# Two of the three branch products of each layer as seven half products, with the next gate's weight sums moved into them

**Profile.** How to read it: one execution, slowest core, us unless ns; L and a number is a source line. 1 busy time by engine, 2 the same in 40 slices (tenths; PEclk the granted TensorE clock), 3 DMA queues, 4 the chain that set the end, 5 groups by cost and what they waited for, 6 DMA issues and landing times.

```text
span 1536.9 us, 21475 instructions
## 1 busy us (share of the span) xinstructions
PE 1280.1 (83%) x8573; PEld 695.1 (45%) x8573; DVE 487.5 (32%) x888; ACT 203.4 (13%) x402; POOL 31.3 (2%) x90
## 2 busy tenths in 40 slices
PE   9999999995775777578999999999677558757787
PEld 5675444652342434234466654455434325424433
DVE  6676442510110111011666664344111101101126
ACT  2312000210100000000212220012110100000011
POOL 2000000000000000000100000000000000000000
PEclk9999999997898889889999999999888879888899
DMA  9643467699999999999856255768999999999990
GB/s 311 224 165 138 163 250 298 252 425 426 426 426 425 423 425 426 427 426 414 286 186 217 91 185 164 262 258 316 425 426 426 426 425 422 425 426 427 426 396 29
DMA packets 109609, 503.86 MB, mean 328 GB/s; under 512 B 15186, under 2 KB 18276, under 8 KB 59492
## 3 DMA queue, kind: packets, MB, share of 16 engines
q1 hardware_dynamic: 108948, 501.85, 81.4%
q10 hardware_dynamic: 592, 1.06, 0.2%
HBM read 501.83 MB, written 1.05 MB: 327 GB/s over the span
## 4 chain that ended last, share of the span: by engine, by line
PE 57%; DMA 38%; DVE 2%; issue 2%; SPq 1%; ACT 0%; POOL 0%; DVEq 0%; ACTq 0%; POOLq 0%
DMA ring<-in_w_down 37%; PE ps L745 16%; PE ps L1310 11%; PE ps L792 7%; PE ps L1106 5%; PE ps L703 4%; PE ps L1274 3%; PE ps L1255 2%; PE ps L719 2%; PE ps L1323 1%; SPq L538 1%; DMA ring<-in_w_in 1%; PE ps L1409 0%; PE ps L887 0%; PE ps L1024 0%
## 5 line engine op out<-in xcount | busy, mean ns | idle before, releaser
L1310 PE MATMUL ps<-ring,pads 128*32 128x512 f32 x384 | 166.7, 824 | 114.6 <-DMA ring<-in_w_down 114.6
L1310 PE MATMUL ps<-scratch,pads 128*32 128x512 f32 x512 | 166.7, 792 | 88.0 <-DMA ring<-in_w_down 88.0
L1274 PE MATMUL ps<-ring,pads 128*32 128x256 f32 x2560 | 227.0, 379 | 0.0
L1274 PEld LDWEIGHTS ps<-ring,pads 128*32 128x32 f32 x2560 | 121.7, 110 | 76.2 <-issue 11.9
L2283 DVE COPY mats<-ps 128x512 f32<-128x512 f32 x32 | 22.1, 692 | 357.7 <-PE ps L1310 357.7
L1255 PEld LDWEIGHTS ps<-pads,xT 128*128 128x128 f32 x960 | 115.5, 198 | 24.9 <-issue 24.9
L1255 PE MATMUL ps<-pads,xT 128*128 128x128 f32 x960 | 116.7, 282 | 10.1 <-issue 10.1
L1323 PE MATMUL ps<-mats,pads 128*128 128x512 f32 x256 | 118.3, 605 | 2.4 <-ACT mats L1602 2.4
L1274 PE MATMUL ps<-scratch,pads 128*32 128x256 f32 x1536 | 116.2, 379 | 0.0
L1310 PEld LDWEIGHTS ps<-ring,pads 128*32 128x32 f32 x384 | 37.5, 145 | 169.7 <-issue 125.3
L792 PE MATMUL ps<-ring,xT 128*128 128x512 f32 x256 | 112.8, 593 | 0.0
(11 more groups left out here) (334 smaller groups left out, 1269.2 us busy)
## 6 DMA issues: line engine op xcount, KB each, us to landing
ring<-in_w_up SPq DMA_DIRECT2D x128, 1024.0 KB, 25.9
scratch<-in_w_gate SPq DMA_DIRECT2D x96, 1024.0 KB, 25.7
scratch<-in_w_down SPq DMA_DIRECT2D x64, 1024.0 KB, 21.5
ring<-in_w_in SPq DMA_DIRECT2D x48, 1024.0 KB, 6.1
ring<-in_w_down SPq DMA_DIRECT2D x48, 1024.0 KB, 23.2
ring<-in_w_gate SPq DMA_DIRECT2D x32, 1024.0 KB, 25.9
x<-in_w_down SPq DMA_DIRECT2D x16, 1024.0 KB, 25.9
ring<-in_w_br SPq DMA_DIRECT2D x12, 1024.0 KB, 9.1
```

What stands on the lines that cost most here:

```text
L1274: ins = mm(ps[32 * j:32 * j + 32, 2, i * 256:i * 256 + 256], xgT[:, k, 32 * j:32 * j + 32], w[j][:, k, :], start=(k == 0), stop=(k == K - 1))
L1310: ins = mm(ps[32 * j:32 * j + 32, n, :], hT[:, cc, 32 * j:32 * j + 32], w[j][:, cc, n * 512:n * 512 + 512], start=(cc == 0), stop=(cc == 1))
```

**Starting point.**

| | before |
|---|---|
| time, median of three runs | 1537.8 us (1537.24 to 1538.93) |
| time of the profiled execution | 1538.65 us |
| its span in the profile | 1536.9 us |
| PE busy | 1280.1 us (83%) |
| DVE busy | 487.5 us (32%) |
| DMA, mean over the span | 328 GB/s |
| chain that ended last | PE 57%, DMA 38%, DVE 2% |

**Task.**

```python
merged = (jax.nn.sigmoid(gt_a) * (y_a @ wb[:SC_WIDTH])
          + jax.nn.sigmoid(gt_b) * (y_b @ wb[SC_WIDTH:SC_WIDTH + GLA_VW])
          + jax.nn.sigmoid(gt_c) * (y_c @ wb[SC_WIDTH + GLA_VW:]))
x = layer_norm(DN_ALPHA * x + merged @ w_o[i], ln1_g[i], ln1_b[i])
y_m = hier_moe(x, w_grp[i], b_grp[i], w_exp[i], b_exp[i], w_gate[i], w_up[i], w_down[i])
```

**Change tried.** It concerns the first two branches of each layer (a and c). Tokens, contracted rows and columns are each cut in two. In place of eight half products there are seven (two calls each, 14 calls in place of 16), on sums of the branch's result (`y_sums`, four operations of 128 x 256) and of its weights (`branch_weight_sum`, four of 128 x 1024, in place in the ring but for one). VectorE combines the partial products out of PSUM (`branch_out`) and merges them in quarters of 512 columns. The next gate's first two weight sums now stand within the branch. The new buffers lie in a part of scratch that takes two early loads of expert weights, so those two loads wait for the merge of branch c. The third branch of the layer is as before.

```diff
@@ -263,6 +263,10 @@
         t1_rv, t1_cx = v2(oYa, SLOT), v2(oM, SLOT)
         cx_u = v2(oM + 3584, 512)
         cx = v2(oAc, T, 512)
+        t2_branch = v2(oSt, 2, 512)
+        ys = [v2(oSt + 1024 + 256 * i, 2, 128) for i in range(4)]
+        branch_u, branch_g, branch_v = (v2(oSt + 2048 + 512 * i, 512) for i in range(3))
+        assert oSt >= slot0 + 3 * SLOT and oSt + 3584 <= slot0 + 5 * SLOT
         glrT = za[:, 0, :]
         router_sums = v2(oAc, 2 * NLG)
         wr_bias = v2(oAc + 2 * NLG, K, NLG)
@@ -336,6 +340,8 @@
         rv_full, rv_read = sem("rv_products"), sem("rv_products_read")
         cx_full, cx_read = sem("cx_products"), sem("cx_products_read")
         product_full, product_read = sem("product_full"), sem("product_read")
+        branch_full, branch_read = sem("branch_products"), sem("branch_products_read")
+        branch_ws, ys_ready = sem("branch_weight_sums"), sem("y_sums")
         sig_ready = sem("sig_ready")
         gate_summed, merged_ready = sem("gate_summed"), sem("merged_ready")
         sig_used, pgs_sig = sem("sig_used"), sem("ple_sigmoid")
@@ -459,7 +465,9 @@
                     sp.wait_ge(sig_used, 6 * L + 6)
                 elif slot == MERGED:
                     wait_full(sp, "mT1_hi", L)
-                elif slot in (EARLY + 1, EARLY + 2, EARLY + 5):
+                elif slot in (EARLY + 1, EARLY + 2):
+                    sp.wait_ge(sig_used, 6 * L + 4)
+                elif slot == EARLY + 5:
                     wait_full(sp, "ybT", L)
                 elif slot >= RING:
                     reader = unit_pos("wbr_b1" if slot == LATE else f"gate_{BRANCHES[-1]}01")
@@ -741,8 +749,9 @@
 
             def product(out, lhsT, rhs, more=False, signal=None):
 
-                for k in range(4):
-                    ins = mm(out, lhsT[:, k, :], rhs[:, k, :], start=(k == 0 and not more), stop=(k == 3),
+                last = lhsT.shape[1] - 1
+                for k in range(last + 1):
+                    ins = mm(out, lhsT[:, k, :], rhs[:, k, :], start=(k == 0 and not more), stop=(k == last),
                              skip_group_check=True)
                     if k == 0:
                         flush(ins)
@@ -1110,6 +1119,34 @@
                     if h == 1:
                         end_job(f"br_{b}{t}", ins)
 
+                def branch_in_seven(n, b):
+
+                    g = 2 * L + n
+                    w0, w1 = (unit(f"wbr_{b}{h}", L).rearrange("p (k n) -> p k n", k=4) for h in range(2))
+                    w11, w21, t3, w22 = w0[:, 0:2, :], w0[:, 2:4, :], w1[:, 0:2, :], w1[:, 2:4, :]
+                    t1, t4 = w11, w21
+                    y11, y12, y22 = yT[b][:, 0:2, 0:128], yT[b][:, 2:4, 0:128], yT[b][:, 2:4, 128:256]
+                    wait_unit(pe, f"wbr_{b}0", L)
+                    start_job(f"br_{b}0", L)
+                    product(half(f"br_{b}0", 0), y11, w11, False, branch_full)
+                    pe.wait_ge(ys_ready, 2 * g + 1)
+                    pe.wait_ge(branch_ws, 4 * g + 2)
+                    product(half(f"br_{b}0", 1), ys[1], t2_branch, False, branch_full)
+                    pe.wait_ge(branch_read, 3 * g + 1)
+                    end_job(f"br_{b}0", product(half(f"br_{b}0", 0), y12, w21, True))
+                    start_job(f"br_{b}1", L)
+                    pe.wait_ge(branch_ws, 4 * g + 3)
+                    product(half(f"br_{b}1", 0), ys[0], t1, False, branch_full)
+                    pe.wait_ge(ys_ready, 2 * g + 2)
+                    product(half(f"br_{b}1", 1), ys[2], t3, False, branch_full)
+                    wait_unit(pe, f"wbr_{b}1", L)
+                    pe.wait_ge(branch_read, 3 * g + 2)
+                    product(half(f"br_{b}1", 0), ys[3], w22, True, branch_full)
+                    pe.wait_ge(branch_ws, 4 * g + 4)
+                    pe.wait_ge(branch_read, 3 * g + 3)
+                    end_job(f"br_{b}1", product(half(f"br_{b}1", 1), y22, t4, True))
+                    pe_release(2)
+
                 def merged_transposes(t):
 
                     pe.wait_ge(merged_ready, 2 * L + t + 1)
@@ -1130,13 +1167,15 @@
                         once(pe, "ya_ready", L)
                     else:
                         wait_read(pe, {"b": "ybT", "c": "yc"}[b], L)
-                    branch(b, 0, 0)
-                    branch(b, 0, 1)
-                    branch(b, 1, 0)
-                    if n == len(BRANCHES) - 1:
+                    if n < len(BRANCHES) - 1:
+                        branch_in_seven(n, b)
+                    else:
+                        branch(b, 0, 0)
+                        branch(b, 0, 1)
+                        branch(b, 1, 0)
                         merged_transposes(0)
-                    branch(b, 1, 1)
-                    pe_release(2)
+                        branch(b, 1, 1)
+                        pe_release(2)
                     if b == "a":
                         yb_transposes()
 
@@ -2049,6 +2088,88 @@
                 def wait_product(n, i):
                     dve.wait_ge(product_full, 5 * (3 * L + n) + i)
 
+                def branch_weight_sum(n, b, i):
+
+                    w0, w1 = (unit(f"wbr_{b}{h}", L).rearrange("p (k n) -> p k n", k=4) for h in range(2))
+                    w11, w21, w12, w22 = w0[:, 0:2, :], w0[:, 2:4, :], w1[:, 0:2, :], w1[:, 2:4, :]
+                    if i == 0:
+                        wait_unit(dve, f"wbr_{b}1", L)
+                        ins = dve.tensor_tensor(w12, w22, w12, ALU.subtract)
+                    elif i == 1:
+                        wait_unit(dve, f"wbr_{b}0", L)
+                        ins = dve.tensor_tensor(t2_branch, w12, w11, ALU.add)
+                    elif i == 2:
+                        ins = dve.tensor_tensor(w11, w22, t2_branch, ALU.subtract)
+                    else:
+                        ins = dve.tensor_tensor(w21, w21, t2_branch, ALU.subtract)
+                    ins.then_inc(branch_ws, 1)
+                    dve.wait_ge(branch_ws, 4 * (2 * L + n) + i + 1)
+
+                def y_sums(n, b):
+
+                    y11, y12 = yT[b][:, 0:2, 0:128], yT[b][:, 2:4, 0:128]
+                    y21, y22 = yT[b][:, 0:2, 128:256], yT[b][:, 2:4, 128:256]
+                    if b == "a":
+                        once(dve, "ya_ready", L)
+                    else:
+                        wait_read(dve, "yc", L)
+                    link(dve.tensor_tensor(ys[0], y21, y22, ALU.add))
+                    dve.tensor_tensor(ys[1], ys[0], y11, ALU.subtract).then_inc(ys_ready, 1)
+                    dve.wait_ge(ys_ready, 2 * (2 * L + n) + 1)
+                    dve.tensor_tensor(ys[2], y11, y21, ALU.subtract)
+                    dve.tensor_tensor(ys[3], y12, ys[1], ALU.subtract).then_inc(ys_ready, 1)
+
+                def branch_out(n, b):
+
+                    g = 2 * L + n
+                    pa, pb = half(f"br_{b}0", 0), half(f"br_{b}0", 1)
+                    pc, pd = half(f"br_{b}1", 0), half(f"br_{b}1", 1)
+
+                    def arrived(i):
+                        dve.wait_ge(branch_full, 5 * g + i)
+
+                    def taken(i, ins):
+                        ins.then_inc(branch_read, 1)
+                        dve.wait_ge(branch_read, 3 * g + i)
+
+                    def merge(t, h, value, of=None):
+                        out, sg = merged[:, t, 512 * h:512 * h + 512], sig[:, t, h, :]
+                        ins = dve.tensor_tensor(out if n == 0 else sg, sg, value, ALU.mult)
+                        if of is None:
+                            link(ins)
+                        else:
+                            done(of, ins)
+                            wait_read(dve, of, L)
+                        if n > 0:
+                            link(dve.tensor_tensor(out, out, sg, ALU.add))
+
+                    arrived(1)
+                    taken(1, dve.tensor_copy(branch_u, pa))
+                    branch_weight_sum(n, b, 2)
+                    arrived(2)
+                    link(dve.tensor_tensor(branch_u, branch_u, pb, ALU.add))
+                    weight_sum(n + 1, BRANCHES[n + 1], 0)
+                    wait_full(dve, f"br_{b}0", L)
+                    branch_weight_sum(n, b, 3)
+                    arrived(3)
+                    taken(2, dve.tensor_tensor(branch_g, branch_u, pc, ALU.add))
+                    arrived(4)
+                    taken(3, dve.tensor_tensor(branch_g, branch_g, pd, ALU.add))
+                    weight_sum(n + 1, BRANCHES[n + 1], 1)
+                    dve.wait_ge(sig_ready, 2 * (3 * L + n) + 2)
+                    merge(0, 0, pa, f"br_{b}0")
+                    merge(1, 1, branch_g)
+                    arrived(5)
+                    link(dve.tensor_tensor(branch_v, branch_u, pc, ALU.add))
+                    merge(0, 1, branch_v)
+                    alone_inc(sig_used)
+                    wait_full(dve, f"br_{b}1", L)
+                    ins = dve.tensor_tensor(branch_u, branch_u, pd, ALU.add)
```

(35 more changed lines are left out.)

**Estimate beforehand.** TensorE was taken to set the pace where the change acts. Per layer 3.43 - 0.5 - 0.8 = 2.1 us, 4.3 us for both layers, gave 1533.5 us, range 1531.0 to 1537.0.

**After the run.**

| | before | after |
|---|---|---|
| time, median of 12 runs each | 1538.06 us (1536.19 to 1540.28) | 1534.95 us (1534.27 to 1537.86) |
| span of the profiled execution | 1536.9 us | 1533.3 us |
| time of that execution | 1538.65 us | 1535.01 us |
| PE busy | 1280.1 us | 1274.5 us |
| DVE busy | 487.5 us | 531.8 us |

It is a gain, but less than half of the 6.9 us that the dropped calls are worth.

A forecast was written before the change was run, and what follows sets the result against it.

The forecast's parts named there:

- Two calls fewer in each of four branches, 6.9 us: In four branches, TensorE at 0.858 us a call saves 1.72 us each by two dropped calls, 6.9 us in all.
- The sixth product waits about 0.25 us, in each of the two branches: In a branch, TensorE's sixth product waits about 0.25 us for VectorE's sum after weight sums of 2.29 and 1.22 us.
- Gate b's third product waits about 0.8 us: In gate b, TensorE wants its third product at 216.3 us, but VectorE's copy of the first makes it about 0.8 us late.
- 2.1 us a layer remain, 4.3 us for both: Per layer, the calls' 3.43 us less waits of 0.5 and 0.8 us leave 2.1 us, 4.3 us for both layers.
- The term of the stops: Per layer, waits for VectorE of 0.5 us at sixth products and 0.8 us at gate b were subtracted from 3.43 us.
- The waits add up one by one: In branches and gate b, the waits of 0.5 and 0.8 us were each subtracted in full from 3.43 us a layer.
- An earlier front part shifts the expert stream whole: In the experts, which wait for loads, the stream restarts when TensorE frees slots, so an earlier start shifts it whole.
- The two delayed loads are harmless: Two early expert weight loads go out near 216 us in place of 212, long before their experts begin at 293.92 us.
- The strongest way to the other side, 3 us lost in each branch: Each branch product waits for VectorE's release, about 3 us a branch lost against 1.72 gained, 1543 us; slower had chance 0.08.
- faster by over 0.2%: For the whole kernel's time, a gain of over 0.2% was given chance 0.69; within 0.2% had 0.23, slower 0.08.

**Why the prediction was right in its mechanism and too high in its gain.**

**Main cause of the measured outcome.** The change drops eight TensorE calls of 0.858 us, 6.9 us in all, and with the calls left out alone the kernel took 1531.02 us beside 1538.29. In each layer TensorE then stops three times for VectorE, twice for 0.30 us at the sixth product of a branch and once for 0.72 us at the third product of gate b, the gate behind branch c, which waits for VectorE's copy of the gate's first product. With the restarts these stops cost 2.02 us a layer: the stretch of branches and gates that they lie in became 1.41 us shorter, not 3.43. That is 2.8 us for both layers, inside the interval of the measured gain (2.5 us, 1.2 to 3.7). With less work for VectorE (the next gate's first weight sum made on a quarter of its columns, and the four additions of branch c left out) all three stops were gone and the stretch took 72.97 us, as with the calls alone (72.98).

Point by point:

- *Two calls fewer in each of four branches, 6.9 us.* Right: a branch without stops takes 12.02 us in place of 13.73.
- *The sixth product waits about 0.25 us, in each of the two branches.* The idle time was 0.30 us, from VectorE's 2.29 us weight sum that stands ahead of what this product needs. With that sum on a quarter of its columns both waits vanished.
- *Gate b's third product waits about 0.8 us.* The idle time was 0.72 us. With four additions of VectorE left out it vanished, and the first experts began 1.0 us earlier.
- *2.1 us a layer remain, 4.3 us for both.* This step failed in size: 1.41 us a layer remained, 2.8 us for both. The term of the stops was put at 1.3 us a layer and measured 2.02. Its idle time was right (1.31 to 1.32 us by the records); missing was what a stop costs beyond it, 0.24 us each, as TensorE's consecutive 0.592 us records no longer overlap by 0.16 us and the first behind a stop is up to 0.075 us longer. Three stops in each of two layers make 1.4 us, which is what lies between 4.3 and 2.8 to within 0.1.
- *The waits add up one by one.* So they do, as they were laid out: gate b's wait was counted from a start that already held the wait at the sixth product, and the sum of the idle time came out. But the waits of branch c and gate b are not independent causes; they are one chain: from the first product of branch c to the copy of gate b's first product VectorE hardly rests (197.63 to 215.88 us). With the weight sum on a quarter of its columns the wait at branch c's sixth product was gone, and the one at gate b grew from 0.72 to 1.18 us.
- *An earlier front part shifts the expert stream whole.* Right: with only the eight calls left out, the kernel took 7.3 us less by the medians (5.2 to 10.0) for 6.9 us in the front.
- *The two delayed loads are harmless.* Right in substance: with only the new wait ahead of those two loads the kernel took 1537.22 us beside 1538.29, ratio 0.9997. In the changed kernel they went out at 215.18 us, with 216 forecast.
- *The strongest way to the other side, 3 us lost in each branch.* It did not occur: a branch lost about 0.5 us with the restart, the gate behind branch c about 1.0.

The forecast of 1533.5 us had the time 1.5 us too low, inside its range. The likeliest outcome by the chances, faster by over 0.2%, did not come: the gain is 0.16%, and the interval (0.08 to 0.24%) only reaches over the bound.

**What to carry to other kernels.**

When a change trades TensorE calls for VectorE work on the same stretch, lay VectorE's operations end to end from the first partial product to the first release that the next stage needs, and compare that sum with TensorE's: here VectorE needed 18.25 us (197.63 to 215.88) from branch c's first product to the copy of gate b's first, and TensorE's calls between the same points, up to gate b's third product, fill 17.17 us (12.02 less 1.72, and 6.87). Count each stop of a matmul stream with its restart, not by its idle time alone: with f32 matmuls of 128x512, about 0.24 us more here. Before an operation is moved to remove a stop, look whether the next stop hangs on the same engine's backlog; if it does, only less work on that engine ahead of the release helps. Here the additions of branch c stand ahead of the copy that gate b waits for; leaving them out removed that stop, whereas moving them behind the copy, which would keep the result, was not tried.

**What the runs showed of the hardware that was not expected.**

- A stop of a TensorE stream costs more than the idle time in the profile. In three kernels with three, two and one stops per layer it was 0.24, 0.24 and 0.22 us more per stop. The longest MATMUL record of the gates and branches was 667 ns in the kernel with three stops, beside 592 for the median and at most 596 in the kernel before. The first weight load behind a stop starts only 0.03 us ahead of its matmul, beside 0.43 us in an unbroken row; that this makes the record longer is not shown.
- A VectorE pace that held in gates and branches: 0.69 us for 128x512, 1.22 to 1.23 for 128x1024 and 2.29 for 128x2048 on f32 tensor_tensor, the same before and after the change, with TensorE's matmuls running beside them. Shape alone does not fix it: in the experts an f32 multiply of 128x256 with a permuted access took 0.61 us, in both kernels, beside 0.42 to 0.43 for the sums of 128x256. By the Trainium skill, "VectorE: DVE Perf Modes", section "⚠️ The TRN2 errata — SBUF-src ops pay a fixed extra latency per instruction", an f32 tensor_tensor add of N elements takes (N + 151)/0.96 ns, 0.691 and 2.291 us for 512 and 2048; the traces agree with 0.69 and 2.29 us. For 256 elements an estimate by that formula is 0.424 us, and the branch's sums took 0.42 to 0.43.
